# A hybrid decoder step on one core: operand splits and gathers moved into the stages before, and the output stage joined to the branch stage

## What was changed

In prompt attention, VectorE masks and subtracts one chunk of h (one of the two per step) in each of the last 16 steps, and the first two sets of gate weights in steps 9 to 12; ScalarE rounds them. In cross attention, GpSimd gathers groups 0 and 1 and makes the first pair's operands; the sample attention has 6 slots for groups instead of 8, reads its latent queries in place, and loads the value slab, of which VectorE splits the first two quarters at steps 27 and 31. The value block splits the other two quarters, all on VectorE, and the first recurrence weights. The output block is gone: its work is the tail of the branch block. Half the output weights are loaded and split, on VectorE and ScalarE, while branch items run, the other half once the last but one branch product is done, and the merged tiles are split by VectorE instead of VectorE and GpSimd, in two buffers instead of three. The store of the finished branches to DRAM is awaited in the branch block instead of at the end of the sample attention.

```diff
@@ prompt attention, VectorE @@
+                def split_ahead(i):
+                    if i == 0:
+                        dve.wait_ge(s_u, UNITS * HA)
+                        dve.wait_ge(s_qc, HA)
+                    c = i // 2
+                    if i % 2 == 0:
+                        masked(hHigh[:, c, :], hT[:, c, :]).then_inc(s_hm, 1)
+                    else:
+                        dve.wait_ge(s_hm, c + 1)
+                        nc.vector.tensor_tensor(hLowR[c], hT[:, c, :], hHigh[:, c, :], ALU.subtract).then_inc(s_hl, 1)
+                    if i in (9, 11):
+                        n = (i - 9) // 2
+                        dve.wait_ge(s_z[n], 16)
+                        masked(flat(zHigh[n]), flat(zLow[n])).then_inc(s_zm, 1)
+                    elif i in (10, 12):
+                        n = (i - 10) // 2
+                        dve.wait_ge(s_zm, n + 1)
+                        nc.vector.tensor_tensor(flat(zLowR[n]), flat(zLow[n]), flat(zHigh[n]), ALU.subtract)\
+                            .then_inc(s_zl, 1)
...
+                    if g >= LAST_PAIR:
+                        split_ahead(g - LAST_PAIR)
@@ prompt attention, ScalarE @@
+                    i = g - LAST_PAIR
+                    if i >= 2 and i % 2 == 0:
+                        high_part(i // 2 - 1)
+                    if i in (11, 13):
+                        gate_high((i - 11) // 2)
                 low(UNIT_STEPS - 1)
+                high_part(DC - 1)
@@ gate projections, TensorE @@
-                        if n == 0:
-                            pe.wait_ge(s_hh, c + 1)
@@ cross attention, GpSimd @@
                 nc.gpsimd.memset(qx, 0.0).then_inc(s_qx0, 1)
+                gather(pool, 0)
+                operands(0)
+                pool.wait_ge(s_cs, NQ)
+                pool.wait_ge(s_co, HC)
+                gather(pool, 1)
@@ sample attention @@
-        LSLOTS = 8
+        LSLOTS = 6
...
+                for i in range(4):
+                    sp.dma_start(vslab[:, 2 * i:2 * i + 2, :], w_cols[:, 2 * i:2 * i + 2, C_I:C_I + 512]).then_inc(s_vs[i], 16)
...
+                    if k in FIRST_SPLITS:
+                        i = FIRST_SPLITS.index(k)
+                        dve.wait_ge(s_vs[i], 16)
+                        v = vslab[:, 2 * i:2 * i + 2, :]
+                        masked(vHigh[i], v).then_inc(s_im0, 1)
+                        dve.wait_ge(s_im0, i + 1)
+                        nc.vector.tensor_tensor(vLowR[i], v, vHigh[i], ALU.subtract).then_inc(s_il0, 1)
@@ value projection @@
-                    pe.wait_ge(s_ih, c // 2 + 1)
+                    if c >= 4:
+                        pe.wait_ge(s_ih, c // 2 - 1)
...
+                for a in range(2):
+                    dve.wait_ge(s_wfq[a], 16)
+                    masked(flat(wfqHigh[:, a]), flat(wfq[:, a])).then_inc(s_qm, 1)
+                    dve.wait_ge(s_qm, a + 1)
+                    nc.vector.tensor_tensor(flat(wfqLowR[a]), flat(wfq[:, a]), flat(wfqHigh[:, a]), ALU.subtract)\
+                        .then_inc(s_qlw, 1)
@@ branch products, SyncE @@
                 for k in range(ITEMS + 4, 2 * ITEMS):
                     load(k)
+                    if k == ITEMS + 4:
+                        sp.wait_ge(s_bp, ITEMS)
+                    for p in range(2 * (k - ITEMS - 4), 2 * (k - ITEMS - 4) + 2):
+                        if p < 2 * EARLY:
+                            output_weights(p)
+                sp.wait_ge(s_bp, 2 * ITEMS - 1)
+                for p in range(2 * EARLY, 2 * DC):
+                    output_weights(p)
@@ branch products, VectorE @@
                 for k in range(ITEMS + 2, 2 * ITEMS):
+                    if k == 2 * ITEMS - 1:
+                        split_y(1)
+                        for p in range(2 * EARLY, 2 * DC - 4):
+                            output_weights(p)
                     consume(k)
                     if k + 3 < 2 * ITEMS:
                         prepare(k + 3)
+                    if k == ITEMS + 3:
+                        split_first()
+                    for p in pieces_at(k):
+                        if p < 2 * EARLY:
+                            output_weights(p)
+                for p in range(2 * DC - 4, 2 * DC):
+                    output_weights(p)
+                split_y(2)
@@ branch products, TensorE @@
+                        for x in range(2):
+                            if i == 0:
+                                pe.wait_ge(s_oh, 2 * c + x + 1)
+                            for part, (y, w) in enumerate(((high, woHighR[c][x]), (low, woHighR[c][x]), (high, woLowR[c][x]))):
+                                mm = nc.tensor.matmul(bank(2 * (i % 2) + x, r), y, w, start=c == 0 and part == 0,
+                                                      stop=c == DC - 1 and part == 2)
```

More of the change, by code:

```diff
@@ L596, in highs_before, with masked, flat @@
             return 8 * (g // STEPS3) + min(g % STEPS3, 8)
+        ITEMS4 = 16
+        work = Arena(after_mem, after_attn_in)
+        hHigh_at = work.at
+        hHigh = work.take(DC, T)
+        hLowR = [rounded(f"h_low{c}", c * T, 1, T)[:, 0, :] for c in range(DC)]
+        hHighR = [rounded(f"h_high{c}", hHigh_at + c * T, 1, T)[:, 0, :] for c in range(DC)]
+        high4_at = [after_prob, after_prob + DC * 128, after_oNat + DC * 128]
+        low4_at = [after_hm - 2 * DC * 128, after_hm - DC * 128, after_oNat]
+        zLow = [Arena(at, WORDS).take(DC, 128) for at in low4_at]
+        zLowR = [rounded(f"gate_weights_low{i}", at, DC, 128) for i, at in enumerate(low4_at)]
+        zHigh = [Arena(at, WORDS).take(DC, 128) for at in high4_at]
+        zHighR = [rounded(f"gate_weights_high{i}", at, DC, 128) for i, at in enumerate(high4_at)]
+        qc_at = WORDS - HC * T
+        qcT = Arena(qc_at, WORDS).take(HC, T)
+        assert high4_at[1] + DC * 128 <= after_ahead <= qc_at
+        SCALE_C = float(EC) ** -0.5
+        s_hm = sem("h_high_masked")
+        s_hl = sem("h_low_ready")
+        s_hh = sem("h_split")
+        s_zm = sem("gate_weight_high_masked")
+        s_zl = sem("gate_weight_low_ready")
+        s_zh = sem("gate_weight_split")
+        s_zc = sem("gate_projected")
+        s_ze = sem("gate_evacuated")
+        s_ag = sem("attention_gated")
+        def masked(high, x):
+            return nc.vector.tensor_scalar(high.bitcast(I32), x.bitcast(I32), -4096, None, ALU.bitwise_and)
+        def flat(w):
+            return w.rearrange("p c e -> p (c e)")
+        LAST_PAIR = STEPS3 * (PAIRS3 - 1)
         with nc.Block() as block:
@@ L912, in weights @@
                     masked(flat(zHigh[n % 3]), flat(zLow[n % 3])).then_inc(s_zm, 1)
[L913 to L920, removed]
+                for n in range(2, ITEMS4):
                     weights(n)
@@ L977, in _ @@
                     mm.then_inc(s_zc, 1)
+        work = Arena(base, WORDS)
+        LSLOTS = 6
+        HS = HA * NS
+        G = 8
+        PAIRS = NB // 2
+        STEPS = PAIRS * (G + 1)
+        lat = [work.take(2, 4 * KVL) for _ in range(LSLOTS)]
+        qpx = [work.take(2, 4, HS)]
+        vs_at = work.at
+        vslab = work.take(DC, 512)
+        latT = work.take(2, 2, 512)
+        ropT = work.take(2, 128)
+        prob = [work.take(512) for _ in range(2)]
+        probT5 = [work.take(4, 2 * HS) for _ in range(2)]
@@ new lines, in build @@
+        acc = work.take(KVL)
+        oRow = work.take(KVL)
+        newScore = work.take(TN)
+        work.at = after_attn_in + 8992
+        assert work.at + LSLOTS * 8 * ROPE <= qc_at and vs_at <= after_attn_in
+        rop = [work.take(2, 4 * ROPE) for _ in range(LSLOTS)]
+        qpx.append(work.take(2, 4, HS))
+        ngmax = work.take(STEPS)
+        nmax5 = work.take(STEPS)
+        alpha = work.take(STEPS)
+        gsum = work.take(STEPS)
+        lsum = work.take(STEPS)
+        rinv5 = work.take(PAIRS)
@@ new lines, in build @@
+        maskNew = work.take(PAIRS, TN)
+        wv_all = work.take(2, HA, VA)
+        aNew = work.take(4, TN)
+        work.at = -(-work.at // 8) * 8
+        vh_at = [work.at, work.at + 1024, vs_at + DC * 512, vs_at + DC * 512 + 1024]
+        assert work.at + 2048 <= WORDS
+        vHigh = [Arena(at, WORDS).take(2, 512) for at in vh_at]
+        vLowR = [rounded(f"value_weights_low{i}", vs_at + i * 1024, 2, 512) for i in range(4)]
+        vHighR = [rounded(f"value_weights_high{i}", at, 2, 512) for i, at in enumerate(vh_at)]
@@ new lines, in build, with rope_queries @@
+        lat_rows = lat_pool[0].rearrange("n (r f) c -> (n r) (f c)", f=4)
+        rope_rows = rope_pool[0].rearrange("n (r f) c -> (n r) (f c)", f=4)
+        s_kv = [sem(f"group_gathered{i}") for i in range(LSLOTS)]
+        s_vs = [sem(f"value_slab_loaded{i}") for i in range(4)]
+        s_im0 = sem("first_value_high_masked")
+        s_il0 = sem("first_value_low_ready")
+        s_ih0 = sem("first_value_split")
+        s_rq = sem("pair_operands_ready")
+        def rope_queries(b):
```

(126 more changed lines are left out.)

371 lines of the change are left out of this document (118 added, 253 removed).

## The program it belongs to

```python
h = rmsnorm(x, g_norm)
z = einsum('btd,de->bte', h, w_in)              # 1024 -> 8352 columns, split in 11 parts
o_a = attend(q_nope, q_pe, ckv, k_pe)           # latent attention: causal for the prompt,
                                                # paged cache of 4096 rows per request for samples
o_b, s_new = hgrn2_recurrence(silu(qb), 1 - f, log(f), i_raw, s0)
o_b = rmsnorm(o_b, g_ho)
o_c = cross_attn(qc_raw, mem_k, mem_v)          # 4 heads, 256 memory tokens
o = stack([o_a * silu(z_a), o_b * silu(z_b), o_c * silu(z_c)])
proj = einsum('btne,ned->btnd', o, w_branch)
gate = sigmoid(g_raw)                           # (b, t, 3, 1024)
y = einsum('btd,de->bte', sum(gate * proj, axis=2), w_out)
return rmsnorm(x + y, g_final)
```

## Where the time went without the edit

| | before |
|---|---|
| median of the timed runs | 2040.85 us |
| the profiled execution's own time | 2041.31 us |
| its span | 2039.5 us |
| mean granted TensorE clock | 0.967 of full speed |
| TensorE busy | 1872.0 us, 92% |
| VectorE busy | 776.7 us, 38% |
| ScalarE busy | 596.5 us, 29% |
| GpSimd busy | 510.5 us, 25% |
| wait of the recurrence's first matmul (L2160) for its split weights | 4.1 us |
| moved by DMA | 175.96 MB, 86 GB/s on average |

### Its profile

How to read it: one execution, slowest core, us unless ns; L and a number is a source line. 1 busy time by engine, 2 the same in 40 slices (tenths; PEclk the granted TensorE clock), 3 DMA queues, 4 the chain that set the end, 5 groups by cost and what they waited for, 6 DMA issues and landing times. The chain is left out here.

```text
span 2039.5 us, 31621 instructions
## 1 busy us (share of the span) xinstructions
PE 1872.0 (92%) x13519; PEld 1521.7 (75%) x13519; DVE 776.7 (38%) x1495; ACT 596.5 (29%) x1160; POOL 510.5 (25%) x392
## 2 busy tenths in 40 slices
PE   5998889887999878999978999999999999999798
PEld 4643455555999635666657989989889999999676
DVE  4025355556000243444421555465552115111432
ACT  3020333334111332323202343433332223222221
POOL 0000000004221007655006700000015454445320
PEclk8998999988999998999989999999999999999899
DMA  8002000001211317865022822222133334333322
GB/s 280 0 0 71 6 11 6 6 1 60 91 42 42 121 47 230 305 218 175 1 78 69 218 63 51 61 51 51 43 113 83 94 82 131 91 94 81 127 73 83
DMA packets 188519, 175.96 MB, mean 86 GB/s; under 512 B 47676, under 2 KB 155772, under 8 KB 188252
## 3 DMA queue, kind: packets, MB, share of 16 engines
q1 hardware_dynamic: 165228, 120.76, 20.2%
q0 software_dynamic: 20592, 52.63, 8.6%
q10 hardware_dynamic: 2560, 0.56, 0.2%
HBM read 153.73 MB, written 27.47 MB: 89 GB/s over the span
## 5 line engine op out<-in xcount | busy, mean ns | idle before, releaser
L884 DVE TENSOR_SCALAR sb<-sb 128x1024 int32<-128x1024 int32 (+4 forms) x127 | 97.8, 777 | 318.9 <-DMA sb<-in_w_branch 160.2
L2533 POOL TENSOR_TENSOR weights_low<-sb 128x1536 fp32r<-128x1536 f32 x42 | 147.1, 3501 | 183.7 <-DVE sb L884 183.7
L2623 PE MATMUL ps<-h_high_again,weights_high 128*128 128x272 f32 x688 | 142.2, 288 | 2.0 <-ACT weights_high L2572 2.0
L2623 PE MATMUL ps<-h_low,weights_high 128*128 128x272 f32 x688 | 142.3, 288 | 0.0
L2623 PE MATMUL ps<-h_high_again,weights_low 128*128 128x272 f32 x688 | 142.2, 288 | 0.0
L615 POOL TENSOR_TENSOR sb<-sb 32x1088 f32<-32x1088 f32 x8 | 19.9, 2483 | 394.1 <-ACT sb L626 394.1
L2160 PE MATMUL ps<-h_high_again,recurrence_weights_high 128*128 128x384 f32 (+1 forms) x432 | 105.4, 353 | 5.4 <-ACT recurrence_weights_high L1918 4.1
L2623 PEld LDWEIGHTS ps<-h_high_again,weights_high 128*128 128x128 f32 x688 | 108.2, 188 | 2.2 <-ACT weights_high L2572 2.2
L2623 PEld LDWEIGHTS ps<-h_high_again,weights_low 128*128 128x128 f32 x688 | 108.4, 188 | 0.0
L2623 PEld LDWEIGHTS ps<-h_low,weights_high 128*128 128x128 f32 x688 | 108.3, 188 | 0.0
L2572 ACT CAST weights_high<-sb 128x1536 fp32r<-128x1536 f32 (+1 forms) x44 | 64.3, 1461 | 130.6 <-POOL weights_low L2533 127.2
(11 more groups left out here) (337 smaller groups left out, 4020.3 us busy)
## 6 DMA issues: line engine op xcount, KB each, us to landing
sb<-in_w_in SPq DMA_DIRECT2D x82, 512.0 KB, 4.1
sb<-in_w_branch SPq DMA_DIRECT2D x48, 256.0 KB, 4.5
sb<-in_x_prompt SPq DMA_DIRECT2D x16, 512.0 KB, 6.7
values_by_level<-values POOLq DMA_DIRECT2D x56, 128.0 KB, 3.5
sb<-values_by_level POOLq DMA_DIRECT2D x7, 896.0 KB, 7.5
out<-sb SPq DMA_DIRECT2D x10, 512.0 KB, 2.9
h_high_in_dram<-h_high SPq DMA_DIRECT2D x8, 544.0 KB, 6.8
h_high_again<-h_high_in_dram SPq DMA_DIRECT2D x8, 544.0 KB, 12.8
```

The costliest lines, as they stand in the source:

```text
L884: return nc.vector.tensor_scalar(high.bitcast(I32), x.bitcast(I32), -4096, None, ALU.bitwise_and)
L2533: nc.gpsimd.tensor_tensor(flat(wLowR[slot]), flat(wLow[slot]), flat(wHigh[slot]), ALU.subtract)\
L2623: mm = nc.tensor.matmul(bank(4 * (k % 2) + s, n=HS2), w[:, c, :], x[:, t0:t0 + HS2], start=c == 0 and part == 0, stop=c == DC - 1 and part ...
```

## On the chip

The edit saved 1.4% of the run time.

The changed kernel took 2014.58 us (median of four runs, 2007.26 to 2017.09), the kernel before on the same chip 2042.68 us: a ratio of 0.9859 with a 95% interval of 0.9827 to 0.989, so 1.4% faster, clear of the noise. The forecast was 1998 us with 1984 to 2012 as the range. The direction was right, the size was not: 28 us came, 43 had been forecast (a sum of 45, of which 2 were held back).

The account below looks back on a forecast made before the run. TensorE is busy 92% of the span, so gains lie where it idles or runs at half clock around stage borders. 16 + 13 + 10 + 3 + 4 - 1 = 45 us, 2 held back: 1998 us, range 1984 to 2012.

Parts of the forecast that it names:

- Output stage: Border from branch products to output projection: starting at once ends the first tile near 1924, about 16 us saved.
- Value projection: Value stage: the 11.4 us wait, less about 1 of block entry, plus some 2.5 of half-clock matmuls, 13 us saved.
- First recurrence weights split one stage earlier: Border before the recurrence: preparing these weights in the stage before saves 3 us of their 4.1.
- The first gather: Entry of the sample attention: preparing the first pair's operands earlier removes a 9.2 us wait, 10 us saved.
- The 2 us held back: Whole kernel: 2 us kept off the 45 us sum for stages where the removed wait uncovers another.
- Cross attention itself: Cross-attention stage: the prediction's sum has no term for its length; the ledger lists its forecast as 0.
- Prompt attention: Last pair: 20 us added to VectorE make attention 8 us longer, projection's first item ends 12 earlier, 4 us net.
- The first two quarters of the value weights split in the sample attention: Sample attention: the subtractions in the last two places cost 1 us more.
- A lower clock over all the denser work: Whole kernel: clock 0.93 instead of 0.967, with attention's 8 us, ends near 2070 us; chance of slower 0.03.

## Review

### Why the prediction was wrong in size

The main cause of the measured outcome is the joined output stage. The last branch matmul and the first output matmul stood 12.4 us apart and now 0.1, and the output projection itself is 7.3 us shorter: 3.3 us of waits for weights and merged tiles inside it are gone, and it no longer starts at half clock. Before, the clock stood at 0.50 in its first microseconds:

```profile
1923.00:1929.00 6.00, 5.33 (x13) 4.19 (x14) 5.96 (x6) 3.53 (x4) 3.02 (x2) 0.50 1.02 394
```

With this part alone, the kernel took 2021.0 us against 2040.42, a ratio of 0.9909 (0.9887 to 0.9931). The rest is 9.5 us at the value projection and 3.2 us before the recurrence, less what two of the moves cost (the splits in prompt attention and the early gathers).

Step by step, as forecast and as measured:

- Output stage, 16 us saved: 19.6. The mechanism held. The residual add of the first tile comes 11.4 us behind the last branch matmul instead of 29.05, so 17.6 us of the 19.6 are there. The other 2 lie behind it: the forecast took the later adds as 11.17 us apart, which its rows do not show; the trace of before has that spacing only from the second add on, and 12.90 us from the first (at 1940.35) to the second:

```profile
1953.25 1.23 DVE L2789 TENSOR_TENSOR sb<-ps,sb 128x1024 f32<-128x1024 f32 x1 [9.79 <-PE ps L2822]
1964.42 1.22 DVE L2789 TENSOR_TENSOR sb<-ps,sb 128x1024 f32<-128x1024 f32 x1 [7.53 <-PE ps L2822]
```

- Value projection, 13 us: 9.5. The 11.4 us wait for split weights is gone. The forecast subtracted 1 us of block entry where TensorE's sequencer needs 3.1, and counted on 2.5 us of half-clock matmuls, of which the projection gave back 1.1 at most (with the stage's old code it took 52.8 us once and 51.9 us another time, now 51.7): it still opens at half clock (0.50 granted from 1037.5 to 1041 us), behind a gap of 3.3 us.
- First recurrence weights split one stage earlier, 3 us: 3.2, as forecast.
- **The first gather, 10 us saved: this step failed, and it is the largest part of the error.** Nothing was saved at the border (9.8 before, 9.7 after), and cross attention became 6.4 us longer. The forecast took the 9.2 us wait at the start of the sample attention for something that goes away when the first operands are ready earlier. But the change also puts a second gather at the end of the cross-attention block, behind TensorE's last attend. Its four issues took 4.7 us, the block ends only when every engine is through, and TensorE got into the next block 9.16 us after its last matmul. With the second gather alone moved behind the border the gap fell to 2.1 us, but 5.6 us came back in the sample attention, because the rows of the second gather then landed late, beside the 2 MB value slab that the change loads at the same moment (396 GB/s, a DMA share of 1.04). With the slab's load moved as well, the wait for these rows was 0.3 us instead of 3.8, and cross and sample attention together took 340.2 us instead of 347.8. In the kernel's time this shows only faintly: the ratio to the kernel before was 0.986 with the second gather moved, as without that, and 0.9831 (0.9807 to 0.9855) with the slab moved too, an interval that overlaps with the full change's. This border thus had three waits in a row, and taking one away uncovered the next. The 2 us held back for such cases in the forecast were far too few.
- Cross attention itself, no cost forecast, 6.4 us measured. TensorE's wait for cached memory keys rose from 2.1 to 4.1 us, the longest single one to 3.3 us, while the rows of the first gather were being fetched (396 GB/s from 691 to 697 us). It was 3.7 to 5.4 us in all five kernels with that early gather and 1.5 to 2.1 us in all three without it; with only the two early gathers taken out, the stage took 77.6 us. Another 2.9 us are a matter of clock: the last attend's eight matmuls took 6.55 us against 3.67 in the kernel before. Before and then after:

```profile
757.24 3.67 PE L1184 MATMUL ps<-sb 128*128 128x512 f32 x8 [0.55 <-ACT sb L1067]
```

```profile
763.40 6.55 PE L1273 MATMUL ps<-sb 128*128 128x512 f32 x8 [0.55 <-ACT sb L1151]
```

From 765 to 768 us the clock stood at 0.50, the lower of its two levels (1.2 GHz instead of 2.4). In the 3.4 us ahead of this attend TensorE had been busy for 1.70 us, with the same short waits (0.55 to 0.61 us) as in the kernel before. The Trainium skill says in "TensorE: Matmul & The Clock Gate", Part 1, that the gate lets four of eight pulses through when the engine has been idle, and that the number of matmuls that run at the low level varies from run to run of one kernel. The trace agrees roughly on the factor, 6.55 to 3.67, but here the engine had been half busy, not idle. That it varies shows in these runs as well: with the code of before in this stage, it took 76.6 us once and 79.0 us another time; in the longer one the last attend took 6.35 us and the clock stood at 0.81 in the last 18 us. Where the last attend ran at the full clock, the stage took 76.6 and 77.6 us without the early gather and 80.4 to 81.3 us with it (four kernels). So about 2.4 us of the 6.4 are within what the clock does from run to run, and the gather's own part is 3 to 4 us.

- Prompt attention, 8 us paid for 12 gained at the gate projections: 15.2 paid for 12.5 gained. The gain was sized right, the cost at half. In the changed kernel VectorE masks and subtracts h and two sets of gate weights between the steps of the last pair of heads. This work, 20 us (measured below as 10.2, 7.1 and 2.4 us), met 18.5 us of idle time, but that idle time was the time in which VectorE waited inside the chain of scores, maximum, exponentials, normalisation and transpose. A subtraction of 1.28 us in front of a maximum delays what TensorE waits for. VectorE's groups after, 431 to 491 us (busy us, mean ns, then idle time before):

```profile
L787 DVE TENSOR_REDUCE sb<-ps 128x1 f32<-128x1024 f32 (+7 forms) x16 | 12.0, 750 | 6.7 <-PE ps L862 6.7
L764 DVE TENSOR_TENSOR h_low<-sb 128x1088 fp32r<-128x1088 f32 x8 | 10.2, 1280 | 0.0
L741 DVE TENSOR_SCALAR sb<-sb 128x128 f32<-128x128 f32 (+7 forms) x17 | 8.6, 506 | 0.6
L624 DVE TENSOR_SCALAR sb<-sb 128x1088 int32<-128x1088 int32 (+1 forms) x10 | 7.1, 711 | 0.0
...
L772 DVE TENSOR_TENSOR gate_weights_low<-sb 128x1024 fp32r<-128x1024 f32 x2 | 2.4, 1219 | 0.0
```

TensorE's waits for the normalisation in the last pair of heads, before and then after:

```profile
PE ps L803 <- DVE sb L694: 4.4, 4, 1.3
```

```profile
PE ps L873 <- DVE sb L741: 14.5, 10, 2.5
```

These are 10.1 of the 15.2 us. The rest is the clock, which the forecast did not price here. In part of a stretch that had run at the higher level, TensorE was granted the lower one: from 486 to 491 us the clock stood at 0.50, after TensorE had been busy for 3.28 of the 5 us from 476 to 481. The same 291 matmuls, before and then after:

```profile
431.00:476.00 45.00, 38.38 (x291) 24.91 (x289) 27.48 (x68) 21.25 (x50) 0.00 (x0) 0.96 0.00 1
```

```profile
431.00:491.00 60.00, 44.03 (x291) 28.29 (x289) 44.55 (x88) 31.27 (x60) 0.00 (x0) 0.84 0.00 1
```

Busy time grew by 5.6 us at a mean clock of 0.84 instead of 0.96. Both came back in every kernel: in this last pair the five with the splits had 14.5 us of waits for the normalisation and a clock of 0.84, the three without them 4.4 us and 0.96. That the pauses brought the clock down is the reading that fits, but no kernel varied them alone. ScalarE's ten casts, which the forecast left out, have no part that these runs show: with them taken out of the steps attention took 300.6 us, and a kernel that kept them there, with the gathers moved instead, took 300.9. With the splits put back into the gate stage, prompt attention and gate projections together took 494.2 us; with them in attention 497.0, and in three kernels with the same code there 494.9 to 497.0.

- The first two quarters of the value weights split in the sample attention, 1 us paid: 0.4.
- A lower clock over all the denser work, named as the strongest way to a slower kernel, did not come: the mean granted clock of the whole kernel was 0.968 after 0.967.

In sum, 45 us forecast less the 26 us between the two spans are 19 us. The border of the gathers accounts for 16.3 of them (nothing instead of 10, and 6.4 paid, of which about 2.4 are the clock's), prompt attention for 6.7 and the value projection for 3.5; the output stage gave 3.6 more than forecast, and the recurrence 3.1, which go with its clock and not with the change: its code took 401.0 us at 0.98 in the kernel before, 397.9 us at 0.99 in the changed one, and 401.0 us at 0.98 again in a kernel with the changed code. Two smaller terms, 0.8 us together, make up the rest. Not settled: whether the splits in attention cost or gain in the kernel's bare time, since their 0.7 to 2.8 us are below what the runs can separate. With them put back alone the ratio to the kernel before was 0.9889 (0.987 to 0.9907), higher than the full change's 0.9859 but with an overlapping interval.

### What to carry to other kernels

A wait at a border of blocks can be the last of several, and the profile names only that one: before forecasting its removal, ask what else must be done before every engine can leave the block (here a gather put at its end), and what the next block then asks of the same DMA. Idle time of an engine inside a step chain is not free room: 20 us of added work in 18.5 us of such idle time made the stage 13 to 15 us longer, so it is better sized as added latency than as filled gaps. What paid in full was the output weights' work in the branch stage, where TensorE runs evenly and loses no time to the splits of VectorE and ScalarE: from its first to its last matmul that stage took 413.2 us before and after.

### What the runs showed of the hardware

- More small pauses in a chain came together with matmuls at the lower clock level (5.6 us of extra busy time beside 10.1 us of extra waits in attention, the longest wait 2.5 us; the clock 0.84 in five kernels and 0.96 in the three without them).
- An indirect gather took GpSimd 1.25 us from issue to issue (773.27 to 774.52), also while DMA moved 396 GB/s. From its last issue's end to TensorE's first matmul in the next block were 3.7 us (775.46 to 779.12); without gathers at the end the gap between TensorE's matmuls at this border was 2.1 us in all.
- Gathers and a plain load together moved 387 to 401 GB/s at a DMA share of 1.03 to 1.05 in windows of 5 us. The Trainium skill gives a ceiling of 435 GB/s for the ports into SBUF ("DMA: Bandwidth & Descriptors", section "Where 436 GB/s comes from"); the trace stays below it, at 92% at most.
- The same stage differs between executions by a few microseconds with the granted clock: cross attention with one code 76.6 and 79.0 us (clock 1.00 and 0.81 near its end), the recurrence with one code 394.8 to 401.0 us (1.00 to 0.98).
